# MoBA mixer of a six-layer transformer stack: the step lists of TensorE, ScalarE and VectorE in another order

## The edit

The three lists of the MoBA mixer, one each for TensorE, ScalarE and VectorE, hold the same steps in another order. Each of the lists for ScalarE and VectorE still has seven splits of a block (in-blocks 2 to 5, the two out-blocks, the MLP's first block); the last ones stand nearer the end of the lists. On TensorE, value products (`mix`) of head pair 2 stand among the products of in-block 4, `turn` 4 among those of in-block 5, and most turns and scores are moved by an eighth or a few. `out_results` on ScalarE and VectorE only counts, it has no instruction.

```diff
-            steps = part("in", 0, 0, 8) + part("in", 1, 0, 5) + [("heads", 0)] + part("in", 1, 5, 8) + part("in", 2, 0, 1)
-            steps += [("scores", 0)] + part("in", 2, 1, 5) + [("turn", 0)] + part("in", 2, 5, 6) + [("scores", 1)]
-            steps += part("in", 2, 6, 8) + [("mix", 0)] + part("in", 3, 0, 3) + [("heads", 1), ("turn", 1)] + part("in", 3, 3, 4)
-            steps += [("mix", 1)] + part("in", 3, 4, 5) + [("scores", 2), ("features", 0)] + part("in", 3, 5, 8)
-            steps += part("in", 4, 0, 1) + [("turn", 2)] + part("in", 4, 1, 2) + [("heads", 2), ("scores", 3)] + part("in", 4, 2, 8)
-            steps += [("turn", 3)] + part("in", 5, 0, 1) + [("scores", 4)] + part("in", 5, 1, 8)
-            steps += [("mix", 2), ("turn", 4), ("mix", 3), ("heads", 3), ("features", 1), ("mix", 4)]
-            steps += [("scores", 5), ("scores", 6)] + part("out", 0, 0, 3) + [("turn", 5), ("turn", 6)] + part("out", 0, 3, 4)
-            steps += [("scores", 7), ("mix", 5), ("mix", 6)] + part("out", 0, 4, 6) + [("features", 2), ("turn", 7)]
-            steps += part("out", 0, 6, 7) + [("mix", 7)] + part("out", 0, 7, 8) + part("out", 1, 0, 1) + [("features", 3)]
-            steps += part("out", 1, 1, 8)
+            steps = part("in", 0, 0, 8) + part("in", 1, 0, 6) + [("heads", 0)] + part("in", 1, 6, 8)
+            steps += part("in", 2, 0, 1) + [("scores", 0)] + part("in", 2, 1, 4) + [("turn", 0)] + part("in", 2, 4, 7)
+            steps += [("scores", 1)] + part("in", 2, 7, 8) + [("mix", 0)] + part("in", 3, 0, 1) + [("turn", 1)]
+            steps += part("in", 3, 1, 2) + [("heads", 1)] + part("in", 3, 2, 4) + [("scores", 2)] + part("in", 3, 4, 8)
+            steps += [("turn", 2)] + part("in", 4, 0, 1) + [("mix", 1)] + part("in", 4, 1, 3) + [("heads", 2)]
+            steps += part("in", 4, 3, 4) + [("mix", 2), ("scores", 3)] + part("in", 4, 4, 6) + [("features", 0)]
+            steps += part("in", 4, 6, 8) + part("in", 5, 0, 3) + [("turn", 3)] + part("in", 5, 3, 4) + [("scores", 4)]
+            steps += part("in", 5, 4, 7) + [("turn", 4)] + part("in", 5, 7, 8)
+            steps += [("mix", 3), ("scores", 5), ("heads", 3), ("features", 1), ("mix", 4)] + [("scores", 6)]
+            steps += part("out", 0, 0, 2) + [("turn", 5)] + part("out", 0, 2, 3) + [("scores", 7), ("turn", 6)]
+            steps += part("out", 0, 3, 4) + [("mix", 5), ("mix", 6)] + part("out", 0, 4, 5) + [("features", 2)]
+            steps += part("out", 0, 5, 6) + [("turn", 7)] + part("out", 0, 6, 7) + [("mix", 7)] + part("out", 0, 7, 8)
+            steps += part("out", 1, 0, 2) + [("features", 3)] + part("out", 1, 2, 8)
             return steps
 
         def moba_scalar_steps():
 
-            steps = [("split", 0), ("split", 1), ("in_results", 0), ("heads", 0), ("split", 0), ("split", 1)]
-            steps += [("in_results", 1), ("scores", 0), ("split", 0), ("split", 1), ("scores", 1), ("in_results", 2)]
-            steps += [("heads", 1), ("split", 0), ("split", 1), ("features", 0), ("scores", 2), ("in_results", 3)]
-            steps += [("heads", 2), ("split", 0), ("split", 1), ("scores", 3), ("in_results", 4), ("scores", 4)]
-            steps += [("split", 0), ("split", 1), ("in_results", 5), ("heads", 3), ("features", 1), ("split", 0)]
-            steps += [("scores", 5), ("scores", 6), ("split", 1), ("scores", 7), ("features", 2), ("features", 3)]
-            steps += [("out_results", 0)]
+            steps = [("split", 0), ("split", 1), ("in_results", 0), ("heads", 0), ("split", 0)]
+            steps += [("scores", 0), ("in_results", 1), ("split", 1), ("split", 0), ("in_results", 2)]
+            steps += [("scores", 1), ("heads", 1), ("split", 1), ("split", 0), ("scores", 2)]
+            steps += [("split", 1), ("in_results", 3), ("split", 0), ("scores", 3), ("heads", 2)]
+            steps += [("split", 1), ("scores", 4), ("features", 0), ("in_results", 4), ("in_results", 5)]
+            steps += [("split", 0), ("heads", 3), ("features", 1), ("scores", 5), ("out_results", 0)]
+            steps += [("split", 1), ("scores", 6), ("split", 0), ("scores", 7), ("features", 2)]
+            steps += [("features", 3), ("split", 1)]
             return steps
 
         def moba_vector_steps():
 
-            steps = [("in_results", 0), ("in_results", 1), ("in_results", 2), ("in_results", 3), ("in_results", 4), ("in_results", 5)]
-            steps += [("split", 0), ("split", 1), ("rope", 0), ("heads", 0), ("split", 0), ("split", 1)]
-            steps += [("scores", 0), ("turn", 0), ("split", 0), ("scores", 1), ("split", 1), ("rope", 1)]
-            steps += [("turn", 1), ("heads", 1), ("outputs", 0), ("split", 0), ("scores", 2), ("features", 0)]
-            steps += [("split", 1), ("rope", 2), ("turn", 2), ("heads", 2), ("scores", 3), ("split", 0)]
-            steps += [("split", 1), ("turn", 3), ("scores", 4), ("split", 0), ("split", 1), ("rope", 3)]
-            steps += [("outputs", 1), ("turn", 4), ("heads", 3), ("features", 1), ("scores", 5), ("scores", 6)]
-            steps += [("split", 0), ("turn", 5), ("turn", 6), ("split", 1), ("scores", 7), ("outputs", 2)]
-            steps += [("turn", 7), ("features", 2), ("outputs", 3), ("features", 3), ("out_results", 0)]
+            steps = [("in_results", 0), ("in_results", 1), ("in_results", 2), ("in_results", 3), ("in_results", 4)]
+            steps += [("in_results", 5), ("split", 0), ("split", 1), ("rope", 0), ("heads", 0)]
+            steps += [("scores", 0), ("split", 0), ("turn", 0), ("scores", 1), ("rope", 1)]
+            steps += [("split", 1), ("turn", 1), ("heads", 1), ("split", 0), ("scores", 2)]
+            steps += [("split", 1), ("split", 0), ("turn", 2), ("outputs", 0), ("rope", 2)]
+            steps += [("scores", 3), ("split", 1), ("heads", 2), ("out_results", 0), ("split", 0)]
+            steps += [("split", 1), ("turn", 3), ("scores", 4), ("turn", 4), ("features", 0)]
+            steps += [("rope", 3), ("outputs", 1), ("scores", 5), ("heads", 3), ("features", 1)]
+            steps += [("scores", 6), ("turn", 5), ("scores", 7), ("turn", 6), ("outputs", 2)]
+            steps += [("split", 0), ("features", 2), ("turn", 7), ("split", 1), ("outputs", 3)]
+            steps += [("split", 0), ("features", 3), ("split", 1)]
             return steps
```

## What the kernel has to compute

```python
def moba_attention(h, w_in, w_out, cos, sin):
    q, k, v = jnp.split(h @ w_in, 3, axis=-1)          # 1024 x 3072 weights
    q = apply_partial_rope(q.reshape(B, S, H, D), cos, sin) * (D ** -0.5)
    k = apply_partial_rope(k.reshape(B, S, H, D), cos, sin)
...
        s_own = jnp.einsum('bhqd,bhkd->bhqk', qi, k_own).astype(f32)
        s_own = jnp.where(own_pos[None, :] <= q_pos[:, None], s_own, -jnp.inf)
        p = jax.nn.softmax(jnp.concatenate([s_sel, s_own], axis=-1), axis=-1).astype(v.dtype)
...
    return o @ w_out                                   # 1024 x 1024 weights
```

## Where the time went without the edit

| | before |
|---|---|
| time, three runs, us | 1502.86, 1507.87, 1507.88 (median 1507.87) |
| the profiled execution's own time, us | 1507.24 |
| span of its core in the trace, us | 1505.5 |
| TensorE matmul busy | 1446.0 us, 96% |
| VectorE busy | 982.0 us, 65% |
| ScalarE busy | 819.4 us, 54% |
| DMA | 242.13 MB, mean 161 GB/s |
| chain that ended last | PE 78%, DVE 9%, ACT 7%, DMA 4% |

### Profiler output for the unedited kernel

The page is one execution under the profiler, slowest core; times in us unless marked ns, Lnnn a source line. Parts: engine busy times, 40 slices in busy tenths (PEclk is TensorE's granted clock), DMA queues, the critical chain, the costliest instruction groups (busy, mean ns, idle before and its releaser), DMA issues.

```text
span 1505.5 us, 19084 instructions
## 1 busy us (share of the span) xinstructions
PE 1446.0 (96%) x7727; PEld 1225.4 (81%) x7727; DVE 982.0 (65%) x1416; ACT 819.4 (54%) x1325; POOL 41.8 (3%) x72
## 2 busy tenths in 40 slices
PE   7999999999999999999999999999999989899988
PEld 6777888888878888887888887778888877788787
DVE  6664665566647655693765567647655698858984
ACT  6675444355535443573543355755443558846883
POOL 3000000000000000000000000000000010102010
PEclk9999999999999999999999999999999999999998
DMA  9343455553434454443445454434454554424430
GB/s 294 116 165 113 168 206 185 185 200 119 168 112 168 172 214 173 155 154 111 169 169 210 181 189 161 168 112 168 169 212 179 175 147 137 168 101 157 144 112 29
DMA packets 119476, 242.13 MB, mean 161 GB/s; under 512 B 3050, under 2 KB 48924, under 8 KB 119388
## 3 DMA queue, kind: packets, MB, share of 16 engines
q1 hardware_dynamic: 117616, 237.25, 44.3%
q0 software_dynamic: 1408, 3.52, 1.0%
q10 hardware_dynamic: 364, 0.13, 0.0%
HBM read 239.84 MB, written 1.05 MB: 160 GB/s over the span
## 4 chain that ended last, share of the span: by engine, by line
PE 78%; DVE 9%; ACT 7%; DMA 4%; issue 1%; SPq 0%; ACTq 0%; DVEq 0%
PE pair L1164 16%; PE pair L1166 15%; PE pair L1165 15%; PE pair L1535 15%; PE pair L1537 8%; DVE wlo L1690 4%; ACT whi L695 3%; PE pair L1357 2%; PE pair L1258 2%; PE pair L1315 2%; DMA raw<-in_diff_w_in 1%; DVE xparts L1726 1%; DMA raw<-in_diff_w_out 1%; ACT xparts L727 1%; PE pair L1336 1%
## 5 line engine op out<-in xcount | busy, mean ns | idle before, releaser
L1690 DVE TENSOR_TENSOR wlo<-raw,whi 128x2048 fp32r<-128x2048 f32 (+2 forms) x240 | 506.3, 2146 | 84.5 <-ACT whi L695 83.7
L695 ACT ACTIVATE whi<-raw 128x2048 fp32r<-128x2048 f32 (+2 forms) x240 | 416.6, 1782 | 90.0 <-DMA raw<-in_mlp_w_down 27.7
L1535 PE MATMUL pair<-xparts,whi 128*128 128x512 f32 x1024 | 260.8, 394 | 7.3 <-DVE xparts L1726 7.1
L1164 PE MATMUL pair<-whi,xparts 128*128 128x512 f32 (+2 forms) x624 | 246.4, 395 | 16.8 <-DVE wlo L1690 8.3
L1164 PE MATMUL pair<-whi,ahi 128*128 128x512 f32 x640 | 254.1, 397 | 0.0
L1166 PE MATMUL pair<-whi,alo 128*128 128x512 f32 x640 | 250.9, 392 | 0.0
L1165 PE MATMUL pair<-wlo,ahi 128*128 128x512 f32 x640 | 250.7, 392 | 0.0
L1166 PE MATMUL pair<-whi,xparts 128*128 128x512 f32 (+2 forms) x624 | 240.6, 386 | 0.0
L1165 PE MATMUL pair<-wlo,xparts 128*128 128x512 f32 (+2 forms) x624 | 239.9, 385 | 0.0
L1535 PEld LDWEIGHTS pair<-xparts,whi 128*128 128x128 f32 x1024 | 184.2, 189 | 44.0 <-issue 6.9
L957 ACT ACTIVATE qkv<-pair 128x512 f32<-128x512 f32 x64 | 38.2, 597 | 274.0 <-PE pair L1537 274.0
(11 more groups left out here) (248 smaller groups left out, 1414.5 us busy)
## 6 DMA issues: line engine op xcount, KB each, us to landing
raw<-in_mlp_w_up SPq DMA_DIRECT2D x32, 2048.0 KB, 8.7
raw<-in_mlp_w_down SPq DMA_DIRECT2D x32, 2048.0 KB, 7.5
raw<-in_diff_w_in SPq DMA_DIRECT2D x22, 1024.0 KB, 7.2
raw<-in_w_in SPq DMA_DIRECT2D x10, 2048.0 KB, 7.8
raw<-in_moba_w_in SPq DMA_DIRECT2D x12, 1024.0 KB, 6.2
raw<-in_diff_w_out SPq DMA_DIRECT2D x4, 2048.0 KB, 7.7
raw<-in_w_uq SPq DMA_DIRECT2D x4, 1152.0 KB, 5.8
raw<-in_moba_w_out SPq DMA_DIRECT2D x2, 2048.0 KB, 8.4
```

The lines of the kernel that those rows point to most:

```text
L695: act.activation(whi[:, s, cols], raw[:, s, cols], ACT.Copy).then_inc(*t["hi_split"].one())
L1164: pe.matmul(dst, x_hi, w_hi, start=first, stop=False)
L1535: pe.matmul(pair[f % 2][:, f // 2, :], w_hi[:, k, f * P:(f + 1) * P], xparts[:, k, :, :].rearrange("p a n -> p (a n)"), start=k == 0, stop ...
L1690: dve.tensor_tensor(wlo[:, s, cols], raw[:, s, cols], whi[:, s, cols].bitcast(FP32), ALU.subtract)\
```

## Forecast, written ahead of the run

The prediction took TensorE to bound the kernel where the change acts. Waits of 1.8 us gone less 1.3 us given back made some 0.5 us gained of 1507.9; it forecast 1507.0 us, range 1502.5 to 1510.5.

## On the chip

New time over old: 0.9976, so close to no change.

| | before | after |
|---|---|---|
| median of 13 runs each, us | 1504.2 (1500.95 to 1508.57) | 1501.5 (1498.67 to 1504.18) |
| ratio of the changed kernel to the one before, 95% interval | | 0.9976 (0.9966 to 0.9987) |
| the profiled execution's own time, us | 1507.24 | 1502.57 |
| span of its core, us | 1505.5 | 1500.8 |
| mean granted clock of the profiled execution | 0.985 | 0.988 |

What follows compares the result with a forecast made beforehand.

Steps and rivals of the forecast that it cites:

- The waits of 0.85 and 0.96 us for the rotation: TensorE's waits for rotated queries and keys ahead of the first and fourth head turns; about 1.8 us forecast to go.
- The wait of 0.30 us for copied probabilities: A TensorE wait in the MoBA mixer, listed among 2.1 us of waits in all.
- Three new waits: TensorE waits in the MoBA mixer behind steps ScalarE does earlier; each 0.3 to 0.6 us, about 1.3 us given back.
- Turn 1, behind the in-results of block 2: ScalarE puts two in-results of 0.69 us ahead of the exponentials of scores 1; turn 1 may wait 0.3 to 0.6 us.
- In-block 5's first product, behind a split ahead of scores 3 and of head copy 2: A ScalarE split of 1.91 us, behind its transfer, moves ahead; block 5's first product may wait 0.3 to 0.6 us.
- Scores 6, behind a split ahead of head copy 3: ScalarE does a split ahead of head copy 3, so scores 6 on TensorE may wait 0.3 to 0.6 us.
- The base: The whole kernel's time before the change, from which the forecast started: 1507.9 us.
- The sum: For the whole kernel: 1.8 less 1.3, some 0.5 us gained of 1507.9; 1507.0 us predicted.
- The splits at the end: Splits of 2.29 us each on VectorE, moved to the end, fall into slack while TensorE still has out-products.

## Looking back

### Why the prediction was wrong

The prediction said: no change that can be seen, 1507.0 us with a range of 1502.5 to 1510.5 us, as 1.8 us of TensorE's waits go and 1.3 us of new ones come. Measured were 1501.5 us and a ratio of 0.9976 (0.9966 to 0.9987): within 0.5%, as forecast, but below the range and clear of noise. The miss of 5.5 us is made of 3.7 us of base and 1.8 us of change (0.9 us forecast against 2.7 us between the medians).

The main cause of the gain: TensorE no longer waits for rotated queries and keys ahead of the first and the fourth head turn (`heads` 0 and 3). In this part "the stage" is the time from the first turn of the stream in the MoBA layer to the first one of its MLP, read from one trace of each kernel. Two small edits of the kernel before take these two waits away: the first head turn one eighth of in-products later, and VectorE's last rotation ahead of the split of the second out-block (with that split and the next one place later, and turn 4's copy ahead of outputs 1). With these two edits alone the stage took 122.95 us, against 124.87 us before and 122.81 us with the whole change.

- **What bounds, and which waits go: right, but for one.** TensorE bounds the stage at a granted clock of 1.00. The waits of 0.85 and 0.96 us for the rotation were forecast to go and are gone. The first went because one more eighth of in-products stands in front of the turn: with that alone put back, the changed kernel's stage took 1.09 us longer. That of the fourth head turn went because VectorE no longer puts two half-block splits, which wait for a transfer, ahead of the last rotation: before, the rotation began at 405.64 us, behind them, though its input was there at 404.15 us. The wait of 0.30 us for copied probabilities went too, and the prediction, which named it, left it out of the 1.8 us.
- **What a wait is worth: sized too small.** The prediction took the idle times as the trace prints them. TensorE's last large product before the first wait starts 1.24 us before the turn (its 0.39 us of busy time and 0.85 us idle), where such products follow each other every 0.23 us:

```profile
339.06 0.39 PE L1165 MATMUL pair<-wlo,xparts 128*128 128x512 f32 x1
339.29 0.39 PE L1166 MATMUL pair<-whi,xparts 128*128 128x512 f32 x1
```

  So this wait cost its idle time and 0.16 us of the last matmul that nothing overlapped, 1.01 us in all. Idle time in the two windows fell by 1.52 us while the stage fell by 2.06 us; 0.16 us at each of the two waits makes 1.84 us of it, an estimate, and the other 0.2 us is not traced to an instruction. "TensorE: Matmul & The Clock Gate" of the Trainium skill, in the section "Step-by-step: what each phase is for", says that a single matmul cannot hide its drain while in a stream the next one covers it; the trace agrees, with 0.39 us for one and 0.23 us from start to start. "Perfetto Trace Analysis" of the Trainium skill says in its opening note that matmul busy time is a bad metric for how close a kernel is to roofline, because matmuls are pipelined; the trace agrees in so far as a window that is busy for 20.00 of 20.00 us counts 0.39 us for matmuls that start every 0.23 us.
- **What is given back: the step of the change that failed.** Three new waits, 1.3 us in all, were forecast, each behind a step that ScalarE now does earlier. (A head copy is ScalarE's rounded part and VectorE's rest of a group of turned heads.) One wait of 0.59 us came, and not for the reason given. The sum of the idle times alone was then 2.11 less 0.59, 1.52 us gained, and not 1.8 less 1.3, 0.5 us.
  - *Turn 1, behind the in-results of block 2: no wait.* Only their second half (0.69 us) delayed the exponentials. These ended at 359.20 us, and TensorE came to the turn at 359.44 us without idle time.
  - *In-block 5's first product, behind a split ahead of scores 3 and of head copy 2: no wait.* The split delayed nothing: ScalarE was idle for 2.49 us between it and the exponentials of scores 3. The rest of head copy 2 was written by 387.99 us (VectorE, 1.22 us from 386.77 us), and in-block 5 began at 388.52 us.
  - *Scores 6, behind a split ahead of head copy 3: 0.59 us of wait, from another cause.* The split was over at 404.63 us, and ScalarE was then idle for 0.91 us until the fourth head turn. The wait is that of the copy itself, 1.02 us on ScalarE and then 1.22 us on VectorE, behind the turn. Before, scores 5 stood between the turn and scores 6; the change puts them ahead of the turn, and less work is left to cover the copy. That a wait came where one was forecast was luck.

```profile
384.10 0.37 ACT L809 ACTIVATE sm<-pair,negm 128x128 f32<-128x128 f32 x1 [2.49 <-DVE negm L1831]
...
402.73 1.90 ACT L700 ACTIVATE whi<-raw 128x2048 fp32r<-128x2048 f32 x1
405.54 1.02 ACT L898 ACTIVATE qk_hi<-pair 128x1024 fp32r<-128x1024 f32 x1 [0.91 <-PE pair L1396]
```

```profile
406.59 1.22 DVE L1904 TENSOR_TENSOR qk_lo<-pair,qk_hi 128x1024 fp32r<-128x1024 f32 x1
```

```profile
359.44 0.82 PE L1341 MATMUL pair<-ident,sm 128*128 128x128 f32 x6
...
407.96 0.39 PE L1320 MATMUL pair<-qk_hi 64*128 64x256 f32 x2 [0.59 <-DVE qk_lo L1904]
```

  These rows are of the changed kernel. The prediction counted each step that moves ahead as a delay of 0.3 to 0.6 us, without asking how long the engine had been idle at that place.
- **No interaction was counted.** The two waits are linked: with the first alone taken away, the second grew from 0.96 to 1.35 us and the stage gained 0.67 us; with the second alone the gain was 0.72 us; with both it was 1.92 us.
- **The base: 3.7 us too high.** The prediction started from 1507.87 us, the median of three runs that lay between 1502.86 and 1507.88 us. Thirteen runs of the same kernel have a median of 1504.2 us, 3.7 us lower. This alone moved the forecast time by more than the change did, and with it the forecast range, which would otherwise have held 1501.5 us.
- **The sum: 0.4 us without a term.** 1507.9 less 0.5 is 1507.4 us, and 1507.0 us was forecast. Nothing in the prediction's working gives the difference.
- **The splits at the end: right that they cost nothing.** The stage with them (122.81 us) and that with the two edits alone (122.95 us) differ by 0.14 us, and behind the fourth head turn the changed kernel has only the wait ahead of scores 6. Interleaving value products and a turn among the in-products, as the change does, but alone on the kernel before, brought no gain up to the fourth head turn, which came 1.15 us later; behind it the clock fell in the one trace taken, so the stage's time is not known but by estimate.
- **What stays open.** The plain ratio of the first 13 runs stands for 3.6 us, the stage for 2.06 us (0.14%). A second set of runs gave 0.9985 (0.9971 to 1.0), near the stage's 0.9986, with an interval that reaches 1.0. At equal mean granted clock the change was worth 1.7 us in these, give or take 1.0. Whether removing waits also makes drops of the clock rarer is not settled: the mean clock was 0.9855 before and 0.9867 with the change in that second set, a difference that may be chance.

### What to carry to other kernels

Where one engine is busy 96% of the time and others feed it by ordered lists, look in its timeline for the few waits it has and ask of each what stands ahead of the missing step on the feeding engine; here a rotation stood behind a split that waited for a transfer. Remove linked waits together, since one alone can hand part of its gain to the next (0.67 and 0.72 us alone, 1.92 us together), and value each at its idle time and the part of the matmul in front that nothing overlaps. Where a step moves ahead of another on a feeding engine, look up how long that engine is idle there before counting a delay. Do not take the base of a forecast from three runs that differ by more than the effect.

### What the runs showed of the hardware

In each of the eight profiled executions the granted clock was below 1.00 for part of the span, at a mean of 0.984 to 0.988, and not always in the same places. Most of the spread between runs goes with it: time falls by 1.04 us for each 0.001 of mean clock over 47 runs, and the standard deviation within a kernel, 2.6 us, is 1.3 us at equal clock. The first layer's stretch, identical in all kernels, took from 127.43 to 132.47 us. In the one profiled execution of the kernel with only the interleaving, the clock was 0.54 of its upper level of 2.4 GHz on average in the 10 us behind a wait of 2.00 us; TensorE had been busy for 8.13 of the 10 us ahead of it. In the kernel before, with waits of 0.96 and 0.30 us at the same place, it stayed at 1.00.
